# Key/value stage of a hybrid transformer block: copies and modulations handed between ScalarE and VectorE

## The edit

The values' copies of all ten tiles go from ScalarE to VectorE. The context's modulation is issued as blocks 0 to 9 in one run on ScalarE, ahead of the first drained tile, and blocks 10 to 15 on VectorE after tile 2. The context's keys are computed right after tile 2's transposition, in banks 6 and 7 instead of 2 and 3; the first queries use bank 0 instead of 6, and the context's values banks 2 and 3 instead of 4 and 5.

```diff
-        def hct(k0, k1):
+        def hct(k0, k1, eng="scalar"):
             for k in range(k0, k1):
-                act(HCT[k].ap, CT[k].ap, AF.Identity, [CT[k], MODCOL[0], MODCOL[1]], [HCT[k]],
-                    bias=MODCOL[0].ap[:, k, 1:2], scale=MODCOL[1].ap[:, k, 1:2])
+                if eng == "scalar":
+                    act(HCT[k].ap, CT[k].ap, AF.Identity, [CT[k], MODCOL[0], MODCOL[1]], [HCT[k]],
+                        bias=MODCOL[0].ap[:, k, 1:2], scale=MODCOL[1].ap[:, k, 1:2])
+                else:
+                    vec(lambda e, k=k: e.tensor_scalar(out=HCT[k].ap, in0=CT[k].ap, scalar1=MODCOL[1].ap[:, k, 1:2], scalar2=MODCOL[0].ap[:, k, 1:2], op0=ALU.mult, op1=ALU.add),
+                        [CT[k], MODCOL[0], MODCOL[1]], [HCT[k]])
...
         def kv_evac(t):
             src = kv_bank[t] if t < NKP else KVS[t - NKP]
             rope(src, 0, 2, t, KR[t % 3])
-            act(Vb[t].ap, src.ap[:, 256:512], AF.Copy, [src], [Vb[t]])
+            vec(lambda e: e.tensor_copy(out=Vb[t].ap, in_=src.ap[:, 256:512]), [src], [Vb[t]])
...
+        hct(0, 10)
         kv_evac(0)
         kv_mm(6, PSB[6])
         kv_add(6)
         kv_mm(7, PSB[7])
         kv_add(7)
         kv_tr(0)
-        hct(0, 3)
         kv_evac(1)
         kv_mm(8, PSB[6])
         kv_add(8)
         kv_mm(9, PSB[7])
         kv_add(9)
         kv_tr(1)
-        hct(3, 7)
         kv_evac(2)
         kv_tr(2)
-        hct(7, 11)
+        hct(10, 16, "vector")
         kv_evac(3)
+        ctx_k(0, PSB[6])
+        ctx_k(1, PSB[7])
         kv_tr(3)
-        hct(11, 16)
         kv_evac(4)
-        ctx_k(0, PSB[2])
         kv_tr(4)
-        ctx_k(1, PSB[3])
         kv_evac(5)
-        q_mm(Wq0, 0, PSB[6])
+        q_mm(Wq0, 0, PSB[0])
         kv_tr(5)
-        rope(PSB[6], 0, 4, 1, QR[0])
-        ctx_v(0, PSB[4])
-        ctx_v(1, PSB[5])
+        rope(PSB[0], 0, 4, 1, QR[0])
+        ctx_v(0, PSB[2])
+        ctx_v(1, PSB[3])
         kv_evac(6)
```

## The program it belongs to

```python
h_ctx = modulate(ctx, mod_c[:, 0], mod_c[:, 1])          # x * (1 + scale) + shift
k_ctx, v_ctx = context_kv(h_ctx, w_in[l])                # h_ctx @ w_in[:, Q_END:V_END]
h = modulate(x, mod[:, 0], mod[:, 1])
q, k, v, u, g = split_projection(h @ w_in)
q = axial_rope(q, rope)
k = axial_rope(k, rope)
attn = windowed_attention(q, k, v, k_ctx, v_ctx, sink)   # 128 queries x (384 + 256) keys
```

## Where the time went without the edit

| what | value |
|---|---|
| time, median of 3 runs | 1510.98 us (1507.45 to 1628.3) |
| profiled execution: its own time / span of its slowest core | 1512.51 / 1511.0 us |
| spans of the 8 cores | 1502.1 to 1511.0 us |
| busy, share of the span | PE 91%, PEld 44%, DVE 44%, ACT 23%, POOL 4% |
| chain that ended last | PE 82%, DMA 6%, DVE 5%, issue 3%, ACT 3% |

### Profiler output for the unedited kernel

One profiled execution on the slowest core, in us unless ns is written; L12 is line 12 of the kernel. 1 busy time (PEld: TensorE's weight loads), 2 busy tenths in 40 slices (PEclk: granted clock), 3 DMA queues, 4 the chain that ended last, 5 costly groups with the idle time before them and its releaser, 6 DMA issues.

```text
span 1511.0 us, 19878 instructions; the slowest of 8 cores (1502.1 to 1511.0 us)
## 1 busy us (share of the span) xinstructions
PE 1374.5 (91%) x7464; PEld 661.1 (44%) x7464; DVE 659.1 (44%) x1139; ACT 346.0 (23%) x603; POOL 54.3 (4%) x101
## 2 busy tenths in 40 slices
PE   0456799999999999999999999999999999999995
PEld 0122355566544444444444444444444444444442
DVE  0012356677767666752344222333222443222677
ACT  0100346655563006421000111000111000111232
POOL 2002000000000000000000000000000000000000
PEclk9955799999999999999999999999999999999998
DMA  9999997568749994399532523524424335239312
GB/s 176 197 200 196 208 167 133 106 126 148 147 120 178 250 171 90 79 152 177 97 77 56 108 61 63 105 56 84 84 57 98 70 59 108 57 70 157 108 78 90
DMA packets 23182, 179.93 MB, mean 119 GB/s; under 512 B 3312, under 2 KB 7664, under 8 KB 12592
## 3 DMA queue, kind: packets, MB, share of 16 engines
q0 software_dynamic: 15824, 155.42, 54.9%
q1 hardware_dynamic: 7264, 23.23, 4.5%
HBM read 311.26 MB, written 8.39 MB: 212 GB/s over the span
## 4 chain that ended last, share of the span: by engine, by line
PE 82%; DMA 6%; DVE 5%; issue 3%; ACT 3%; another core or an unknown queue 1%; DVEq 0%; POOL 0%; ACTq 0%; POOLq 0%
PE psd L348 33%; PE ps L348 33%; PE ps L510 7%; DMA regW<-w_ada 6%; PE ps L356 2%; ACT regD L337 2%; PE ps L474 1%; PE psd L510 1%; PE ps L719 1%; PE ps L425 1%; DVE regB L871 1%; DVE regA L1079 1%; PE psd L663 1%; DVE regD L1050 1%
## 5 line engine op out<-in xcount | busy, mean ns | idle before, releaser
L348 PE MATMUL psd<-regC,regW 128*128 128x512 bf16 (+1 forms) x1104 | 244.9, 379 | 3.1 <-ACT regC L337 3.1
L348 PE MATMUL ps<-regC,regW 128*128 128x512 bf16 x1040 | 230.0, 379 | 2.2 <-ACT regB L337 1.6
L337 ACT ACTIVATE regD<-ps 128x512 f32<-128x512 f32 (+1 forms) x97 | 60.8, 627 | 537.2 <-PE ps L348 510.1
L348 PEld LDWEIGHTS psd<-regC,regW 128*128 128x128 bf16 x1104 | 109.2, 99 | 132.8 <-issue 5.9
L348 PEld LDWEIGHTS ps<-regC,regW 128*128 128x128 bf16 x1040 | 101.4, 98 | 125.9 <-issue 4.6
L348 PE MATMUL ps<-regW,regB 128*128 128x512 bf16 x512 | 120.9, 379 | 2.7 <-ACT regD L337 2.7
L1038 DVE TENSOR_TENSOR regW<-regD 128x512 bf16<-128x512 f32 x64 | 44.3, 693 | 180.1 <-ACT regD L337 180.1
L348 PE MATMUL ps<-regW 128*128 128x512 bf16 x512 | 120.9, 379 | 0.0
L348 PE MATMUL psd<-regW 128*128 128x512 bf16 x448 | 105.8, 379 | 0.0
L348 PE MATMUL psd<-regW,regB 128*128 128x512 bf16 x448 | 105.8, 379 | 0.0
L510 PE MATMUL ps<-regW,regA 128*128 128x512 bf16 x400 | 97.6, 387 | 8.4 <-DVE regD L552 5.9
(11 more groups left out here) (167 smaller groups left out, 1470.3 us busy)
## 6 DMA issues: line engine op xcount, KB each, us to landing
regW<-w_ff POOLq DMA_DIRECT2D x31, 2048.0 KB, 13.6
regW<-w_ada POOLq DMA_DIRECT2D x23, 2048.0 KB, 22.4
regW<-w_in POOLq DMA_DIRECT2D x7, 2048.0 KB, 18.5
regA<-x_tm SPq DMA_DIRECT2D x8, 1024.0 KB, 24.7
regW<-w_out POOLq DMA_DIRECT2D x4, 2048.0 KB, 18.6
regC<-xT POOLq DMA_DIRECT2D x12, 640.0 KB, 35.1
y<-regA SPq DMA_DIRECT2D x7, 1024.0 KB, 3.9
regB<-xT POOLq DMA_DIRECT2D x4, 640.0 KB, 43.8
```

The costliest lines, as they stand in the source:

```text
L337: return e.activation(out=out_ap, in_=in_ap, func=func, **kw)
L348: ins = te.matmul(ps_ap, lhsT=l, rhs=r, start=(i == 0), stop=(i == n - 1))
```

## A guess before measuring

The prediction took TensorE to bound the kernel as a whole, though it stands still where the change acts. Keys 5 us earlier and the 0.68 us wait gone made 5.6: 1511.0 - 5.6 = 1505.4; predicted 1505.5 us, between 1500 and 1511.

## Timing with the edit

About level: a run takes 0.23% less time than it did.

| what | before | after |
|---|---|---|
| time, median of 13 runs | 1509.34 us | 1505.40 us |
| ratio of the runs, 95% interval | | 0.9977 [0.9968, 0.9986] |
| profiled execution: its own time / span of its slowest core | 1512.51 / 1511.0 us | 1504.67 / 1503.1 us |
| start of VectorE's second-to-last latent modulation, mean of the cores | 160.9 us | 156.9 us |
| from there to the context's keys (all 8 cores) | 21.1 to 21.2 us | 15.9 us |

The kernel got faster by 3.5 us (0.14% to 0.32%, so 2.1 to 4.8 us). A few executions in which one die ran slower are left out of every ratio, and of the medians given with the experiments. The two profiled executions differ by more, 7.8 us, but 4.0 us of that on the mean of the cores (4.9 us on core 1, the slowest in both) stood there before the changed code began: the modulation weights arrived earlier.

The account below looks back on a forecast made before the run.

Parts of the forecast that it names:

- VectorE sets the new start of the keys: Before the context's keys: ScalarE through by 173.5 us, VectorE's operations put the keys at about 181, 5 us earlier.
- The clock stays low for the context's keys: At the context's keys: the gap of over 5 us leaves the clock at 0.50; if spared, about 3 us more gained.
- The wait of 0.68 us before the first queries' transposition, for a copy out of a shared bank, goes: Before the first queries' transposition: TensorE's wait for the copy out of shared bank 5 disappears, 0.68 us.
- Three copies on VectorE in the query stage cost up to 1.3 us: Query stage: three value copies now fall to VectorE, at 0.42 us each, giving back up to 1.3 us.
- Everything behind is one TensorE chain, so the gain of 5.6 us stays: Behind the context's keys and first queries' transposition: one TensorE chain to the end, keeping the 5.6 us gain.
- the way to end slower: Start of attention: full DMA queues land query weights no earlier, attention's start stays, copies add 1.3 us: 1512; slower by over 2%: 0.01.

## Afterwards

### Why the prediction was right, and where it was too sure

Forecast were 1505.5 us and a gain of 5.6 us; measured were 1505.4 us and, as a ratio, a gain of 3.5 us (2.1 to 4.8). The time fits in part by luck, since the kernel before came out at 1509.3 us over more runs, not at 1511.0; the sum started 1.7 us too high and took off about 2 us too much.

**Main cause.** The gain comes from the earlier start of the context's keys: from a fixed point just ahead of the changed code (VectorE's second-to-last modulation of the latent tokens) they start after 15.9 us instead of 21.2, on every core. Before, they waited for the last of sixteen modulations, which ScalarE did between the tiles, while TensorE stood idle. Moving ten of the modulations into ScalarE's idle time ahead of the first tile did most of it: with that alone the keys started after 17.8 us and the kernel ran at 0.9981 [0.9971, 0.9991] of the time before, the gain of the whole change as far as can be told. The values' copies on VectorE, alone, left the time as it was (1.0002 [0.9990, 1.0014]).

**VectorE sets the new start of the keys: right.** The prediction had ScalarE through with its ten modulations early, and added up VectorE's operations to a start of the context's keys at about 181 us of the old trace's time, 16.1 us after the fixed point; it was 15.9 us, and the last releaser was a modulation on VectorE. The six modulations there took 2.0 us from the first's start to the last's end, within the 1.1 to 2.5 us allowed.

**The early place of the keys: not priced by itself, and it matters.** With the keys put back behind tile 3's transposition they started after 18.6 instead of 15.9 us: that transposition stands ahead of them in TensorE's queue and waits for VectorE, and behind it the queue spends another 1.0 us on ten waits, already met, for ScalarE's modulations.

**The clock stays low for the context's keys: right.** On the slowest core the granted clock stood at 0.50 (1.2 GHz) from 174.4 to 181.0 us, and the keys ran from 175.8 to 182.0. Their 32 matmuls took 386 ns on average, 395 ns before. The shorter gap spared nothing there.

**The wait of 0.68 us before the first queries' transposition, for a copy out of a shared bank, goes: right.** It stood on all eight cores before and on none after.

**Three copies on VectorE in the query stage cost up to 1.3 us: right in direction, smaller in size.** Scores to gated mixer went from 216.6 to 217.0 us, and back to 216.6 with the copies on ScalarE: 0.4 us. In exchange the copies on VectorE keep TensorE from waiting for ScalarE's queue: with the copies back on ScalarE, a transposition waited 1.12 us for one of them. In the kernel's time neither shows: with the copies back on ScalarE it ran at 0.9985 [0.9975, 0.9996] of the time before, with the whole change at 0.9977 [0.9968, 0.9986].

**"Everything behind is one TensorE chain, so the gain of 5.6 us stays": this step failed.** At the first attention scores the first profile after still had 5.4 us of it; the kernel's time kept 3.5. Two losses show.

The first is a load. The first queries stand behind the context's keys, and their weights are what the prediction set aside as the way to end slower. In the first profile after one core of eight waited 3.4 us for them, in a second profile of the same kernel five did, for 0.3 to 6.0 us; in the kernel before none did, since its queries began 26 to 28 us after the fixed point instead of 22. The weights landed about as late there: 15.7 to 26.4 us after the fixed point in the kernel before, on four cores later than 22 us, against 16.8 to 24.4 and 18.6 to 27.4 us in the two profiles of the change. Where the weights are late the gain at the scores shrinks. On the worst core the scores came some 2 us later than on the slowest core before: TensorE waited 6.0 us, meanwhile its clock fell from 1.00 to 0.50, and the queries took 6.43 us instead of 3.62. With half of the query weights left out no core waited, and the ratio to before was 0.9964 [0.9951, 0.9977] beside 0.9988 [0.9972, 1.0004] for the change in the same session. So this load takes part of the gain, a different part in each execution; how much of the time, overlapping intervals show only roughly.

The second lies further back, and the wait for the query weights does not explain it: from the first scores to the end of the kernel the cores took 1308.7 us on average before, and 1310.1, 1310.2 and 1310.5 us in the three profiles that hold all of the change, the last one that with half of the query weights. Of these 1.4 to 1.8 us, 0.4 stand before the gated mixer, with the copies on VectorE. In the first profile, where only one core waited, this is the larger loss: 5.4 us at the scores had become 4.0 us at the end.

What stays open: how the missing gain divides between the two in the timed executions, and where the rest of the second comes from. About 1.0 us of it stands between the gated mixer and the second MLP matrix (301.4 us on average before, 302.4 to 302.6 after), a stretch that spreads from 299.9 to 306.9 us among the cores. Some of it can be seen there: in the first profile the granted clock stood at 0.81 for 4.9 us on the four cores of one die, and in the other two TensorE waited 0.5 to 1.9 us for a later load, about 490 us after the fixed point, on four and six cores against two before. Whether the change causes either isn't shown. Nor were the six modulations on VectorE and the exchange of banks tried by themselves.

### What to carry to other kernels

Look for idle time of the slow engine ahead of the stage, not only for another engine to take the work: most of this gain came from starting work earlier on the same engine. Where an earlier start is won while the DMA queues are full, find the next thing that arrives by DMA, and compare its landing with the new time of use on all cores and in more than one profile, since a load that is just in time in one run is late in the next. A wait of TensorE costs twice when its clock falls in it. Follow a gain of a few us to the end of the kernel, not only to the end of the stage: here 5.4 us at the scores were 4.0 us at the end.

### What the runs showed of the hardware

Landing times wander by several microseconds: from the fixed point used above, the weights of the first queries landed after 15.7 to 27.4 us on the 24 cores of three executions, and held TensorE on 1 core of 8 in one execution of the change and on 5 of 8 in another, with the DMA share at about 1.0 in both. They are issued behind the context and the rotary tables, on one queue. The Trainium skill, "DMA: Bandwidth & Descriptors", section "Two DMAs through the same engine are not ordered", says that within one queue of one engine descriptors start in order; what no run here shows is how much of the wander is the queue's own backlog and how much the other cores' traffic.

The start of a stage wanders too, and the slowest core sets the metric: that fixed point (VectorE's second-to-last modulation of the latent tokens) lay between 153.4 and 164.9 us over all profiled cores, a spread larger than the whole gain, while the stretch from it to the context's keys repeated within 0.02 us on all 24 cores that ran the change's order up to there.

A wait that is already met still takes time in TensorE's queue: with the context's keys behind tile 3's transposition, ten such waits, one for each of ScalarE's modulations, took 0.106 us each, about 1.0 us in all, on all 8 cores.
